# Five changes of order in a one-core hybrid encoder layer: scaling, banks, squares, ring loads, row sums

### What is the reference?

```python
def reference(x, meta_tokens, ...):                 # x (1, 1024, 1024), 16 meta tokens: L = 1040
    h = concat([meta, x]);  hn = rms_norm(h, g_mix_pre)
    c_q, c_kv, k_rope, hq, hf_fwd, hf_bwd, hi, hg, gate_a, gate_h = split(hn @ w_in)
    a = mla(c_q, c_kv, k_rope, ...)                 # rms_norm of the latents c_q (384) and c_kv (256), 8 heads
    r = hgrn2(hq, hf_fwd, hf_bwd, hi, hg, ...)      # values hi, 8 heads, both directions
    mixed = sigmoid(gate_a) * a + sigmoid(gate_h) * r
    h = h + rms_norm(mixed @ w_o, g_mix_post)
    hn = rms_norm(h, g_ffn_pre)
    ff = (silu(hn @ w_gate) * (hn @ w_up)) @ w_down # d_ff = 2816
    return (h + rms_norm(ff, g_ffn_post))[:, 16:]
```

### What was edited?

It changes the order of operations in five places. In the first stage VectorE scales tile k+1 ahead of the low part of tile k, and the low part of the weights of part 3 goes from GpSimd to VectorE, behind tile 6. The latents' projections use bank 3 for entry 3. In the latents stage ScalarE makes its three squares ahead of the table load and the weight copy. In the down stage the ring loads of tiles 16 to 25 are issued between the quarters of A22, the quarters 0 and 1 of A21 come behind them, and tiles 12 to 14 and 16 to 17 of the second product are split in other places. The row sums are two tiles later in two places: the FFN's square sum of the second half and the result's square sum of the first half.

```diff
@@ -148,6 +148,7 @@
         SUMS = UNITS + 3
         token_rs = sb("token_rs", [P, 2 * UNITS])
         BANKS = 7
+        LAST_PART_AT = 6
         bank = [c.enter_context(nc.psum_tensor(f"n_bank{i}", [P, HALF], F32)) for i in range(BANKS)]
         sum_bank = c.enter_context(nc.psum_tensor("n_sums", [P, HALF], F32))
         sem = t.sem
@@ -351,15 +352,26 @@
                                   ALU.subtract).then_inc(lb_diff, 1)
                 dve.wait_ge(rs_ready, 4)
                 dve.wait_ge(gained, KT)
-                for tile in range(UNITS):
+                def scale(tile):
                     at = tokens(tile)
                     dve.wait_ge(v_done, UNITS + tile + 1)
                     dve.tensor_tensor(X[:, :, at], X[:, :, at],
                                       rs[:, at].unsqueeze(1).to_broadcast([P, KT, at.stop - at.start]), ALU.mult
                                       ).then_inc(scaled, 1)
+
+                scale(0)
+                for tile in range(UNITS):
+                    at = tokens(tile)
+                    if tile + 1 < UNITS:
+                        scale(tile + 1)
                     dve.wait_ge(hn_hi_done, tile + 1)
                     dve.tensor_tensor(hn_lo[:, :, at], X[:, :, at], hn_hi[:, :, at].bitcast(F32), ALU.subtract
                                       ).then_inc(hn_lo_done, 1)
+                    if tile == LAST_PART_AT:
+                        dve.wait_ge(vw_hi_done, pieces(3))
+                        dve.wait_ge(vw_lo_done, pieces(2))
+                        dve.tensor_tensor(vw_lo[1], vw_raw[1], vw_hi[1].bitcast(F32), ALU.subtract
+                                          ).then_inc(vw_lo_done, 1)
                 dve.wait_ge(lb_exp, 1)
                 dve.tensor_scalar(t.lb[:], t.lb[:], 1.0, 1.0, ALU.add, ALU.mult).then_inc(lb_sum, 1)
                 dve.wait_ge(lb_sum, 1)
@@ -379,7 +391,7 @@
                 pool.memset(meta_hi[:, :, META:].bitcast(F32), 0.0).then_inc(padded, 1)
                 pool.memset(meta_lo[:, :, META:].bitcast(F32), 0.0).then_inc(padded, 1)
                 pool.wait_ge(added, KT - 1)
-                for part in range(1, 4):
+                for part in range(1, 3):
                     weight_lo(part)
                 for i in range(2):
                     pool.wait_ge(block_hi_done.sem, i + 1)
@@ -463,7 +475,7 @@
 
 
 OF_HEAD = Projections([CHUNKS3 if n == "ff" else CHUNKS2 for n in IN_HGRN], [0, 1, 2, 3] + [0, 1, 2] * 3)
-OF_LATENTS = Projections([CHUNKS2 if n == "cq" else CHUNKS3 for n, _ in LATENTS], [0, 1, 2] * 5)
+OF_LATENTS = Projections([CHUNKS2 if n == "cq" else CHUNKS3 for n, _ in LATENTS], [0, 1, 2, 3] + [0, 1, 2] * 4)
 N_PROJ = OF_HEAD.after[-1]
 
 
@@ -1191,9 +1203,8 @@
                 for x in TILES:
                     if x not in BY_DVE:
                         act.activation(square[x][:], raw[x], ACT.Square).then_inc(squared[x], 1)
-                    if x == ("ckv", 0):
-                        act.preload_act_table_set("natural_log_exp_and_others")
-                        weight_hi(0)
+                act.preload_act_table_set("natural_log_exp_and_others")
+                weight_hi(0)
                 rms("ckv", KVT)
                 for i in range(KVT):
                     latent_hi("ckv", i)
@@ -2004,6 +2015,7 @@
         RING = 16
         LATE_TILE = DT - 1
         TILES_AHEAD = {1: range(0, 3), 2: range(3, 5), 3: range(5, 7)}
+        FIRST_AHEAD = {1: range(0, 1), 2: range(1, 4), 3: range(4, 7)}
         PRODUCTS = 7
         w_raw, w_hi, w_lo = weights.blocks()
         over_hi, over_lo = (x[:].rearrange("p (j n) -> p j n", j=4) for x in (weights.over_hi, weights.over_lo))
@@ -2364,13 +2376,15 @@
                 sp.wait_ge(ring_lo, LATE_TILE + 1)
                 for j in range(6, 8):
                     load_ring(j)
+                for r in range(2):
+                    load_quarter(A22, r)
+                for j in range(8, 11):
+                    load_ring(j)
+                load_quarter(A22, 2)
+                for j in range(11, 13):
+                    load_ring(j)
+                load_quarter(A22, 3)
                 for r in range(ROWS_):
-                    load_quarter(A22, r)
-                for r in range(2):
-                    load_quarter(A21, r)
-                for j in range(8, 13):
-                    load_ring(j)
-                for r in range(2, ROWS_):
                     load_quarter(A21, r)
                 for j in range(13, 24):
                     load_ring(j)
@@ -2675,7 +2689,7 @@
                     if 0 < e <= ROWS_:
                         keep_unit(e - 1)
                     if i + 1 < len(ORDER):
-                        for n_ in TILES_AHEAD.get(r, ()):
+                        for n_ in (TILES_AHEAD if i else FIRST_AHEAD).get(r, ()):
                             tile_hi(DT * (i + 1) + n_)
                     if 4 * ROWS_ < e <= 5 * ROWS_:
                         for q in range(2):
@@ -3154,7 +3168,7 @@
                                      down_tile("lo", g), n_ == 0, n_ == DT - 1)
                         if r == ROWS_ - 1 and n_ < DT - 1:
                             last.then_inc(ring_free, 1)
-                        if e == UNITS - ROWS_ and n_ == 7:
+                        if e == UNITS - ROWS_ and n_ == 9:
                             add_up_first()
                     last.then_inc(unit_done, 1)
 
@@ -3194,7 +3208,7 @@
                     project(KT + m, {0: (4, lambda: add_up_o(0)), 5: (3, lambda: add_up_h(0))}.get(m, (None, None)))
                 for e in range(TILES):
                     direct(e, True, {0: (5, lambda: add_up_o(1))}.get(e, (None, None)))
-                    direct(e, False, {2: (5, lambda: add_up_h(1))}.get(e, (None, None)))
+                    direct(e, False, {2: (7, lambda: add_up_h(1))}.get(e, (None, None)))
                 for mat in range(MATS):
                     for i in range(PRODUCTS):
                         multiply(mat, i)
```

### What did one profiled run look like?

One profiled execution on the slowest core, in us unless ns is written; L12 is line 12 of the kernel. 1 busy time (PEld: TensorE's weight loads), 2 busy tenths in 40 slices (PEclk: granted clock), 3 DMA queues, 4 the chain that ended last, 5 costly groups with the idle time before them and its releaser, 6 DMA issues. The chain is left out here.

```text
span 2064.7 us, 32612 instructions
## 1 busy us (share of the span) xinstructions
PE 2012.2 (97%) x12308; PEld 1704.9 (83%) x12308; DVE 1402.0 (68%) x2105; ACT 960.4 (47%) x1575; POOL 331.8 (16%) x228
## 2 busy tenths in 40 slices
PE   8999999999999999989999999999999999999998
PEld 8998888888888888778888888777888888877886
DVE  3402855857658567558888888568787776766786
ACT  7313453544554535455555555555422232344343
POOL 1110000000000000031322221120155454410000
PEclk9999999999999999999999999999999999999999
DMA  5111111121121111222121111454342232355434
GB/s 192 61 64 62 47 57 63 51 71 36 66 71 39 63 61 42 82 90 61 40 73 41 48 46 36 146 186 148 126 170 103 102 110 95 111 194 194 156 112 151
DMA packets 90848, 189.26 MB, mean 92 GB/s; under 512 B 8352, under 2 KB 29280, under 8 KB 90368
## 3 DMA queue, kind: packets, MB, share of 16 engines
q1 hardware_dynamic: 90752, 187.97, 26.5%
HBM read 139.83 MB, written 48.10 MB: 91 GB/s over the span
## 5 line engine op out<-in xcount | busy, mean ns | idle before, releaser
L89 PE MATMUL h_bank<-hn_hi,w_hi 128*128 128x512 f32 (+2 forms) x952 | 363.0, 381 | 2.7 <-ACT raw L728 1.5
L91 PE MATMUL h_bank<-hn_hi,w_lo 128*128 128x512 f32 (+2 forms) x952 | 353.0, 371 | 0.0
L90 PE MATMUL h_bank<-hn_lo,w_hi 128*128 128x512 f32 (+2 forms) x952 | 352.4, 370 | 0.0
L89 PEld LDWEIGHTS h_bank<-hn_hi,w_hi 128*128 128x128 f32 x952 | 178.9, 188 | 29.5 <-issue 4.8
L91 PEld LDWEIGHTS h_bank<-hn_hi,w_lo 128*128 128x128 f32 x952 | 178.7, 188 | 27.8
L90 PEld LDWEIGHTS h_bank<-hn_lo,w_hi 128*128 128x128 f32 x952 | 179.1, 188 | 23.4
L728 ACT COPY raw<-h_bank 128x512 f32<-128x512 f32 (+2 forms) x119 | 63.8, 543 | 260.0 <-PE h_bank L91 229.6
L907 DVE TENSOR_TENSOR w_lo<-w_raw,w_hi 128x1024 fp32r<-128x1024 f32 x52 | 63.5, 1221 | 113.2 <-ACT w_hi L708 113.2
L1566 ACT CAST prob_hi<-a_bank 128x512 fp32r<-128x512 f32 x139 | 79.8, 587 | 97.6 <-PE a_bank L1898 96.7
L1155 POOL MEMSET ckv_hi<- 128x224 f32 x1 | 0.3, 284 | 730.3 <-POOLq L595 730.3
L89 PE MATMUL f_bank<-t_hi,set_hi 128*128 128x512 f32 x288 | 112.0, 389 | 0.0
(11 more groups left out here) (457 smaller groups left out, 5430.9 us busy)
## 6 DMA issues: line engine op xcount, KB each, us to landing
w_raw<-in_w_hgrn SPq DMA_DIRECT2D x54, 512.0 KB, 3.3
w_raw<-in_w_ffn SPq DMA_DIRECT2D x34, 512.0 KB, 4.1
down_raw<-in_w_down SPq DMA_DIRECT2D x16, 704.0 KB, 6.2
ring_raw_first<-down_tiles SPq DMA_DIRECT2D x39, 256.0 KB, 4.5
ring_raw_second<-down_tiles SPq DMA_DIRECT2D x37, 256.0 KB, 4.4
raw_up<-in_w_ffn SPq DMA_DIRECT2D x18, 512.0 KB, 4.6
down_tiles<-over_w_lo SPq DMA_DIRECT2D x30, 256.0 KB, 2.0
w_raw<-in_w_out SPq DMA_DIRECT2D x14, 512.0 KB, 4.4
```

Of the source, the lines that this page charges most:

```text
L89: pe.matmul(out, wh, xh, start=start, stop=False)
L90: pe.matmul(out, wh, xl, start=False, stop=False)
L91: return pe.matmul(out, wl, xh, start=False, stop=stop)
```

### How long did it take before?

| what | before |
|---|---|
| time, median of 3 runs | 2069.06 us |
| profiled execution: own time, span | 2066.53 us, 2064.7 us |
| TensorE busy | 2012.2 us (97%) |
| VectorE, ScalarE, GpSimd busy | 1402.0, 960.4, 331.8 us |
| TensorE busy in 40 to 92 us (first stage) | 48.92 of 52 us |
| TensorE busy in 740 to 876 us (last turn of projections, latents) | 130.20 of 136 us |
| TensorE busy in 1840 to 1886 us (begin of the down stage) | 40.80 of 46 us |
| TensorE's wait for `square_sum` at the sum in the last four units | 0.9 us |
| VectorE, low part of tile 3 in the first stage, from 74.08 us | 4.43 us; the others took 1.23 us |
| GpSimd, low part of the weights of part 3, from 72.81 us | 4.62 us |
| ScalarE in the latents stage: table load; idle after it, released by the weights' DMA | 1.28 us; 1.41 us |
| VectorE, rotary multiply, from 863.20 us | 3.25 us |
| SyncE's issue of the six quarters A22 and A21 0, 1; of the four ring tiles behind them | from 1851.22 us; from 1857.45 us |

### What was expected?

TensorE, busy 2012.2 of 2064.7 us, was taken to set the time, with only its idle time able to change. Savings of 3.0 + 1.5 + 0.8 + 0.9 + 0.2 + 4.3 = 10.7 us gave 2058.4 us, range 2055.5 to 2062.5.

### Did it help?

The edit saved 0.79% of the run time.

The changed kernel took 2052.87 us (median of 4 runs, 2051.87 to 2053.74) against 2068.9 us for the kernel before beside it (2067.73 to 2071.16). The ratio is 0.9921, with a 95% interval of 0.9904 to 0.9938: 16.0 us faster in the medians. The profiled execution took 2052.04 us with a span of 2050.3 us, 14.4 us less than the 2064.7 us before.

The account below looks back on a forecast made before the run.

Parts of the forecast that it names:

- First stage: Token tiles before the first projection: scaling the next tile ahead ends TensorE's waits for low parts, all 3.0 us.
- Both causes that the forecast named: First stage: scale, high part and low part run one after the other; a VectorE low part beside GpSimd took 4.43 us.
- Fourth bank: Latents' projections: the 1.5 us wait for a copy out of bank 0 goes, and nothing behind it waits.
- Latents: Squares first shift other work into ScalarE's wait; VectorE's rotary multiply limits the gain to about 0.8 of 1.2 us.
- FFN's row sum: FFN: the later sum ends a 1.1 us wait, but TensorE then waits for the last normalized low part: 0.2 us.
- Result's row sum: Final sum, in the down stage: making it later saves 0.9 us.
- Down stage: Taking tiles 12 to 14 later and ring loads first saves 4.3 of 5.2 us of waits on weights and tiles.
- the early weight part and the ring loads work in series: Down stage, follow-up theory: load order alone gives about 213 us, tile split alone about 216.3 us.
- The risk named for a slower kernel: Down stage: a blocked ring load delays quarters, stalling VectorE; two units of about 7.6 us lost give 2074 us; slower 0.02.

### Why the direction was right and the size was wrong

The forecast was 2058.4 us, 2055.5 to 2062.5, a gain of 10.7 us. Measured were 2052.87 us and a gain of 16.0 us in the medians, 14.4 us in the profiled executions.

The main cause: TensorE was the bound all along, and the change took away stalls of it without making new ones. The most came from the begin of the down stage: with its load order and tile split put back the stage took 216.1 us against 210.4 us after the change, and the kernel 2060.61 us against 2052.87. The first stage gave 4.4 us; with the scaling put back alone its end came 3.7 us later, 0.4 us of that from a drop of the clock ahead of its waits. Together they are about 10 of the 14.4 us. The fourth bank (1.7 us) and the order of the squares (0.9 us) were not tested alone; their shares are read from the two traces. Of the 3.7 us between 10.7 and 14.4, about 3.0 are the restarts of 11 stalls, and most of the rest is idle time of the down stage that the forecast kept back.

- Each term of the sum was the idle time in a wait row and nothing beside it: this is the step that failed. A stall costs its idle time and a restart of about 0.27 us, because matmuls that overlap by 0.16 us no longer do and the second one starts late; the profile counts that as busy. With the result's sum put back by two tiles, 0.93 us of idle cost 1.20 us. The whole kernel shows it: idle fell by 11.5 us and busy by 2.9 us at the same 12308 matmuls.
- First stage, 3.0 us for the waits on low parts: the mechanism was right and the size off: 4.4 us. Five stalls with 3.0 us of idle make 3.0 + 5 x 0.27 = 4.4. Both causes that the forecast named were at work. The chain of scale, high part and low part took 3.47 us a tile where TensorE needs 2.88; and the longest of the five waits, 1.66 us, ended when the VectorE operation slowed to 4.43 us beside GpSimd did. That operation took 3.2 us over its usual 1.2; what it leaves of the 4.4 us, about 1.1, is by estimate the chain's own. Scaling ahead cures both: with the low part back on GpSimd and the operation at 4.79 us, the stage ended at 121.4 us against 121.2.
- Fourth bank, 1.5 us, as nothing behind it waits: 1.7 us, that is 1.5 and one restart.
- Latents, 0.8 us of the 1.2 us wait for the low part, as VectorE's rotary multiply is in the way: 0.9 us measured, but not by that way, so the near number is luck. That wait grew to 1.4 us; the 0.9 us wait for a square went instead. The rotary multiply took 1.24 us, not 3.25, as it began 0.56 us ahead of GpSimd's weight part and not 0.2 us behind it; GpSimd's took 2.90 us, not 2.35. VectorE was free early and waited 1.70 us for ScalarE, whose inverse root was ready 1.4 us sooner after the last projection; about 0.4 us of this went again as VectorE's next two multiplies took 2.77 us, not 2.39.
- FFN's row sum, 0.2 us, as the wait only moves: it did. The 1.1 us wait for the sum became one of 0.8 us for the last normalized low part, and the stretch got 0.2 us shorter.
- Result's row sum, 0.9 us: 1.2 us measured, the idle time and a restart.
- Down stage, 4.3 of 5.2 us of waits: measured 7.3 us less the 1.2 of the sum, 6.1 us. The forecast left 0.9 us of the 5.2 without giving a reason. All 5.2 went; the 0.4 us wait that is left in the stage is another, 0.3 us before. Three stalls fewer add 0.8 us of restarts. That the early weight part and the ring loads work in series was right: the new load order alone took 214.7 us and left 2.3 us of wait for weights, the new split alone 217.9 us and left 3.9 us of wait for tiles (both with a drop of the clock in them). The risk named for a slower kernel, VectorE held up by the first sum of two quarters, came about as a wait of 4.45 us on VectorE and cost nothing, as TensorE waited for nothing there (start us, us, wait of 4.45 us in brackets):

```profile
1864.64 1.62 DVE L2822 TENSOR_TENSOR down_raw<-down_raw 128x1408 f32<-128x1408 f32 x1 [4.45 <-DMA down_raw<-in_w_down]
```

- Nothing was said of TensorE's clock, and it matters for the timed median. In the kernels with the down stage wholly or partly put back, the granted clock fell to half behind a stall of 2.3 to 3.9 us in each of three profiled runs; one such stretch of 3.4 us costs up to 1.7 us, and less where TensorE would have waited anyway. At a mean granted clock of 1.000 the kernel before took 2065.66 to 2066.53 us and the changed one 2051.87 and 2052.04 us, about 14 us apart; at 0.994 the kernel before took 2074.96 us. A kernel with fewer stalls has fewer places where this can happen, which would fit the 1.6 us between 14.4 and 16.0; but the interval of the ratio alone (12.8 to 19.9 us) covers it, stalls that the change left in place saw such drops in other runs (with the two sums put back near 854, 922, 1290 and 1305 us), and it is not settled.

### What carries over to other kernels?

When one engine is busy 97% of the span, list its waits, and price each as its idle time plus a restart, read from the starts around one stall (here 0.26 to 0.28 us of TensorE, with 256 or 512 columns); then ask of each wait which data would come late once it is gone. Compare the start of each stage in the two traces, not busy sums. Where a cast, a copy and the next weights share one in-order engine, put what waits for a DMA behind what is ready, and load in the order of use; here the new split alone only moved the wait, and the new load order alone left one of 2.3 us.

### What did the runs show of the hardware that was not expected?

- A stall of a few microseconds can cost more than itself: in the run with the down stage put back the granted clock was 1.00 up to 1850 us, 0.60 from 1850 to 1854 and 0.98 from 1854 to 1858, behind a wait of 2.5 us. Matmuls of 512 columns then started 0.43 us apart instead of 0.23. It isn't certain: before the change a wait of 2.2 us was followed by a clock of 1.00, and so was one of 2.5 us in the first stage with the scaling put back. And with the scaling put back the clock was at 0.57 from 36 to 40 us, though TensorE was busy for all of those 4 us and of the 4 us ahead. The Trainium skill, "TensorE: Matmul & The Clock Gate", Part 1, gives the two levels as 1.2 and 2.4 GHz; the distances of 0.43 and 0.23 us come near that ratio (1.9 for 2).
- Executions of the kernel before differed by up to 9.7 us (2065.26 us at a mean clock of 0.999, 2074.96 us at 0.994), more than most terms of this change.
- When VectorE and GpSimd each work on two SBUF inputs at once, the one that began later took longer. VectorE beside GpSimd's weight part, begun behind it: 4.43 us (before) and 4.79 us (low part back on GpSimd) instead of 1.22, and 3.25 instead of 1.24 in the latents. Begun 0.56 us ahead of it: 1.24 us, and GpSimd took 2.90 us instead of 2.35.
